# Three schedule edits in a fused two-block model kernel: LayerNorm scale and bias on VectorE, a shallower attention loop, an earlier table store

### What does this kernel compute?

```python
def layer_norm(x, g, b):
    mu = jnp.mean(xf, axis=-1, keepdims=True)
    var = jnp.mean(jnp.square(xf - mu), axis=-1, keepdims=True)
    y = (xf - mu) * lax.rsqrt(var + LN_EPS) * g + b

def dsa_mixer(x, w_in, kv_norm_g, kidx_ln_g, kidx_ln_b, w_out, rel_bias):
    ...                       # 16 heads, 256 queries in two blocks of 128, top 64 keys chosen by an indexer
    logits = jnp.einsum('bthc,btjc->bthj', qb, kv_sel) * (KV_LATENT ** -0.5)
    logits = logits + bias    # bias = rel_bias[bucket(t - s)]
    logits = jnp.where(valid, logits, -jnp.inf)
    p = jax.nn.softmax(logits, axis=-1)
    o = jnp.einsum('bthj,btjc->bthc', p, kv_sel)
    return o @ w_out

def second_block(x, ...):
    for i in range(2):        # i = 0: short convolution, i = 1: dsa_mixer
        m = short_conv_mixer(...) if i == 0 else dsa_mixer(...)
        x = layer_norm(DEEPNORM_ALPHA * x + m, ln1_g[i], ln1_b[i])
        f = hier_moe(x, ...)  # 64 experts
        x = layer_norm(DEEPNORM_ALPHA * x + f, ln2_g[i], ln2_b[i])
```

### What does the change do?

The diff has three parts.

1. LayerNorm: VectorE now applies gain and bias too. It alternates between multiplying tile k by the reciprocal and a tensor_scalar (multiply, add) for tile k-1. ScalarE's Identity activations go. The attention's high-part copy on ScalarE now waits for a mark that VectorE sets when its attention part begins.
2. Attention loop: VectorE normalises unit n-1 instead of n-2 in turn n, TensorE transposes n-1 instead of n-2 and multiplies values for n-2 instead of n-3, and ScalarE copies n-2 instead of n-3 and a finished head one turn earlier. The buffer LG2 has two places instead of three, PR2 three instead of four.
3. Table store: the 8 stores are issued together in layer 0's mixer, behind the decay exponentials and ahead of the first gate tile, instead of one in each of the last 8 steps of the feed-forward behind that mixer.

```diff
@@ scalar, layer_norm
-            def layer_norm(b, gain, bias, i):
+            def layer_norm(b):
                 ...
                 deviation(RS[:, 0:SEQ], b + 1, "eps_ln", SEQ, std_ready)
-                for k in range(KD):
-                    at = i * KD + k
-                    st.need(x_scaled)
-                    st.done(A(X2[:, k, :], R2[:, k, :], ACT.Identity, scale=small(gain)[:, at:at + 1],
-                              bias=small(bias)[:, at:at + 1]), x_tile)
@@ vector, layer_norm
                 then(v.reciprocal(RS[:, 0:SEQ], RS[:, 0:SEQ]))
-                for k in range(KD):
-                    st.done(TT(R2[:, k, :], R2[:, k, :], RS[:, 0:SEQ], ALU.mult), x_scaled)
+                for k in range(KD + 1):
+                    if k < KD:
+                        st.done(TT(R2[:, k, :], R2[:, k, :], RS[:, 0:SEQ], ALU.mult))
+                        scaled = st.last
+                    if k > 0:
+                        at = i * KD + k - 1
+                        dve.wait_ge(*before)
+                        st.done(TS(X2[:, k - 1, :], R2[:, k - 1, :], small(gain)[:, at:at + 1],
+                                   small(bias)[:, at:at + 1], ALU.mult, ALU.add), x_tile)
+                    before = scaled
@@ scalar, attention
-                act.wait_ge(x_tile, x_at["attention"])
+                st.need(x_made)
@@ tensor, attention loop
-                for n in range(len(units) + 3):
+                for n in range(len(units) + 2):
                     if n + 1 < len(units):
                         scores(n + 1)
-                    if 2 <= n < len(units) + 2:
-                        turn_rows(n - 2)
-                    if n >= 3:
-                        values(n - 3)
+                    if 1 <= n <= len(units):
+                        turn_rows(n - 1)
+                    if n >= 2:
+                        values(n - 2)
@@ scalar, attention loop
-                    if 3 <= n < len(units) + 3:
-                        m, t = n - 3, units[n - 3][1]
+                    if 2 <= n < len(units) + 2:
+                        m, t = n - 2, units[n - 2][1]
                         copy(PT2[:, m % 2, 0:t + 1, :], ...
-                    if n >= 4 and units[n - 4][1] == 1:
+                    if n >= 3 and units[n - 3][1] == 1:
@@ vector, attention loop
-                        lg = LG2[:, n % 3, 0:ns]
+                        lg = LG2[:, n % 2, 0:ns]
                         ...
-                    if n >= 2:
-                        m = n - 2
+                    if n >= 1:
+                        m = n - 1
                         ...
                         st.need(a2d)
                         st.done(v.reciprocal(ST2[:, r, 3:4], ST2[:, r, 2:3]))
@@ scalar, ffn and mixer
-                    if bias_rows and f >= NF - COPIES:
-                        store_bias_rows(f - NF + COPIES)
...
                 st.done(A(DEC, BC[:, :, 63:256:64], ACT.Exp), a2d)
+                if l == 0:
+                    store_bias_rows()
                 for g in range(QUARTERS_FIRST // 4):
                     gate_tile(l, g)
```

More of the change, by code:

```diff
@@ L382, in build_model @@
         xa_ready, o_made = sem("attention_input_high_ready"), sem("head_output_ready")
-        x_at = {"attention": 3 * KD, "end": 5 * KD}
-        x_scaled = sem("scaled_tile")
+        x_at = {}
         h_loaded, norm_loaded, small_loaded = sem("h_loaded"), sem("norm_constants_loaded"), sem("smalls_loaded")
@@ L478, in build_model @@
         BIAS0, BIAS1 = a(NH2, P), a(NH2, SEQ)
-        RL, LG2, PR2, PT2, M8, ST2 = a(2, SEQ), a(3, SEQ), a(4, SEQ), a(2, 2, P), a(8), a(8, 4)
+        RL, LG2, PR2, PT2, M8, ST2 = a(2, SEQ), a(2, SEQ), a(3, SEQ), a(2, 2, P), a(8), a(8, 4)
         a = Arena()
@@ L956, in turn_rows @@
                     turns(2 + n % 2, "act", None,
-                          [(bank[2 + n % 2][:, s * P:(s + 1) * P], PR2[:, n % 4, s * P:(s + 1) * P])
+                          [(bank[2 + n % 2][:, s * P:(s + 1) * P], PR2[:, n % 3, s * P:(s + 1) * P])
                            for s in range(t + 1)])
@@ L1193, in layer_norm, with ffn @@
                 deviation(RS[:, 0:SEQ], b + 1, "eps_ln", SEQ, std_ready)
-                for k in range(KD):
-                    at = i * KD + k
-                    st.need(x_scaled)
-                    st.done(A(X2[:, k, :], R2[:, k, :], ACT.Identity, scale=small(gain)[:, at:at + 1],
-                              bias=small(bias)[:, at:at + 1]), x_tile)
[L1200 to L1206, removed]
+            def ffn(first=False, dense_next=False, next_gain=None, n=T):
                 if first:
@@ L1261, in last_tiles, with store_bias_rows @@
                     warm(ACT.Sqrt)
+            def store_bias_rows():
+                for c in range(COPIES):
+                    n = P // COPIES
+                    dst = table_dram[:, c * n * PITCH:(c + 1) * n * PITCH].rearrange("h (p x) -> h p x", x=PITCH)
+                    src = BROW[c * NH2:(c + 1) * NH2, :].unsqueeze(1).to_broadcast([NH2, n, ROW])
+                    act.dma_start(dst[:, :, 0:ROW], src).then_inc(tbl_w, 16)
             def gate_tile(l, g):
@@ L1389, in attention @@
                 units = [(h, t) for h in range(NH2) for t in range(2)]
-                for n in range(len(units) + 4):
+                for n in range(len(units) + 3):
                     if n < len(units):
@@ L1394, in attention @@
                         st.need(d2a)
-                        st.done(A(PR2[:, n % 4, 0:ns], LG2[:, n % 3, 0:ns], ACT.Exp,
+                        st.done(A(PR2[:, n % 3, 0:ns], LG2[:, n % 2, 0:ns], ACT.Exp,
                                   scale=-1.0, bias=ST2[:, n % 8, 1:2], accum_out=ST2[:, n % 8, 2:3]), a2d)
-                    if 3 <= n < len(units) + 3:
-                        m, t = n - 3, units[n - 3][1]
+                    if 2 <= n < len(units) + 2:
+                        m, t = n - 2, units[n - 2][1]
                         copy(PT2[:, m % 2, 0:t + 1, :], 2 + m % 2,
                              bank[2 + m % 2][:, 0:P * (t + 1)].rearrange("p (a b) -> p a b", b=P), a2p)
-                    if n >= 4 and units[n - 4][1] == 1:
-                        h = units[n - 4][0]
+                    if n >= 3 and units[n - 3][1] == 1:
+                        h = units[n - 3][0]
                         st.need(bank_full["act"][4 + h % 2])
@@ L1449, in _ @@
                 mixer(l)
-                ffn(dense_next=True, next_gain=3 * KD if l == 0 else None, n=T if l == 0 else SEQ,
-                    bias_rows=(l == 0))
+                ffn(dense_next=True, next_gain=3 * KD if l == 0 else None, n=T if l == 0 else SEQ)
             rms_norm(SEQ)
             convolution()
-            layer_norm(0, "ln1g", "ln1b", 0)
+            layer_norm(0)
             experts(0)
-            layer_norm(4, "ln2g", "ln2b", 0)
+            layer_norm(4)
             attention()
-            layer_norm(4, "ln1g", "ln1b", 1)
+            layer_norm(4)
             experts(1)
-            layer_norm(4, "ln2g", "ln2b", 1)
+            layer_norm(4)
         @block.vector
@@ L1505, in normed, with layer_norm @@
                                 ALU.mult, ALU.mult), s)
-            def layer_norm(b):
+            def layer_norm(b, gain, bias, i):
                 st.need(bank_full["dve"][b])
@@ L1737, in attention @@
             def attention():
+                mark(x_made)
                 st.need(bank_full["dve"][0])
@@ L1777, in attention @@
                 units = [(h, t) for h in range(NH2) for t in range(2)]
-                for n in range(len(units) + 2):
+                for n in range(len(units) + 1):
                     if n < len(units):
@@ L1797, in attention @@
                                                        accum_out=ST2[:, s, 1:2]), d2a)
-                    if n >= 2:
+                    if n >= 1:
                         dve.wait_ge(*inverse)
-                        st.done(TS(PR2[:, m % 4, 0:ms], PR2[:, m % 4, 0:ms], ST2[:, r, 3:4], None, ALU.mult), d2p)
+                        st.done(TS(PR2[:, m % 3, 0:ms], PR2[:, m % 3, 0:ms], ST2[:, r, 3:4], None, ALU.mult), d2p)
                 for k in range(KD):
@@ L1953, in _ @@
             convolution()
-            layer_norm(0)
+            layer_norm(0, "ln1g", "ln1b", 0)
             experts(0)
-            layer_norm(4)
+            layer_norm(4, "ln2g", "ln2b", 0)
+            x_at["attention"] = st.sent[x_tile]
             attention()
-            layer_norm(4)
+            layer_norm(4, "ln1g", "ln1b", 1)
             experts(1)
-            layer_norm(4)
+            layer_norm(4, "ln2g", "ln2b", 1)
+            x_at["end"] = st.sent[x_tile]
         @block.gpsimd
```

### Where does the old version spend its time?

One profiled execution on the slowest core, in us unless ns is written; L12 is line 12 of the kernel. 1 busy time (PEld: TensorE's weight loads), 2 busy tenths in 40 slices (PEclk: granted clock), 3 DMA queues, 4 the chain that ended last, 5 costly groups with the idle time before them and its releaser, 6 DMA issues.

```text
span 2772.0 us, 46738 instructions
## 1 busy us (share of the span) xinstructions
PE 2573.4 (93%) x18898; PEld 2053.6 (74%) x18898; DVE 994.6 (36%) x2374; ACT 839.6 (30%) x1448; POOL 902.2 (33%) x373
## 2 busy tenths in 40 slices
PE   7999999999999999999989799999988879999997
PEld 7997667999999766799989555555567675555554
DVE  3411533543442153354245432332324533232233
ACT  4331312444443131254433222121123632212112
POOL 6870002788788200178867000000015330000000
PEclk9999989999999999999999899999998989999999
DMA  7545312556554532145554799999963159999996
GB/s 237 173 149 139 121 31 73 163 174 198 185 183 147 139 113 61 61 152 185 173 143 129 323 417 421 421 421 421 421 218 113 41 207 370 422 421 421 421 421 263
DMA packets 287879, 644.01 MB, mean 232 GB/s; under 512 B 35584, under 2 KB 209792, under 8 KB 238336
## 3 DMA queue, kind: packets, MB, share of 16 engines
q1 hardware_dynamic: 284672, 635.79, 62.0%
q10 hardware_dynamic: 2176, 3.15, 0.6%
q0 software_dynamic: 896, 3.15, 0.4%
HBM read 637.85 MB, written 4.19 MB: 232 GB/s over the span
## 4 chain that ended last, share of the span: by engine, by line
PE 81%; DMA 10%; DVE 6%; ACT 2%; issue 1%; SPq 0%; POOL 0%; DVEq 0%; ACTq 0%
PE bank L559 37%; PE bank L523 10%; DMA wring<-in_exp_w 9%; PE bank L1089 7%; PE bank L1067 6%; PE bank L653 5%; PE bank L1100 3%; PE bank L1046 3%; PE bank L1059 3%; PE bank L741 1%; PE bank L592 1%; DVE ARENA L1916 1%; PE bank L814 1%; DVE XN_rounded L1525 1%; PE bank L533 1%
## 5 line engine op out<-in xcount | busy, mean ns | idle before, releaser
L1971 POOL TENSOR_TENSOR wring_rounded<-wring,wring_rounded 128x1024 fp32r<-128x1024 f32 (+1 forms) x336 | 873.7, 2613 | 323.4 <-ACT wring_rounded L1160 322.9
L559 PE MATMUL bank<-SQ_rounded,wring_rounded 128*128 128x272 f32 (+1 forms) x3456 | 648.5, 288 | 28.8 <-POOL wring_rounded L1971 17.9
L559 PEld LDWEIGHTS bank<-SQ_rounded,wring_rounded 128*128 128x128 f32 x3456 | 545.3, 191 | 31.0 <-POOL wring_rounded L1971 13.9
L559 PE MATMUL bank<-XN_rounded,wring_rounded 128*128 128x272 f32 (+1 forms) x1728 | 497.2, 288 | 0.0
L1160 ACT ACTIVATE wring_rounded<-wring 128x1024 fp32r<-128x1024 f32 (+1 forms) x336 | 374.8, 1116 | 351.2 <-PE bank L559 345.7
L559 PE MATMUL bank<-ARENA_rounded,wring_rounded 128*128 128x272 f32 (+1 forms) x3456 | 438.1, 289 | 9.5 <-DVE ARENA_rounded L1733 4.2
L559 PEld LDWEIGHTS bank<-ARENA_rounded,wring_rounded 128*128 128x128 f32 x3456 | 433.5, 191 | 12.6 <-DVE ARENA_rounded L1733 4.4
L559 PEld LDWEIGHTS bank<-XN_rounded,wring_rounded 128*128 128x128 f32 x1728 | 329.8, 191 | 0.1
L1089 PE MATMUL bank<-wring,ARENA 128*32 128x512 f32 x2048 | 246.3, 598 | 40.3 <-DVE ARENA L1916 30.2
L1432 ACT ACTIVATE ARENA<-bank 128x512 f32<-128x512 f32 x128 | 76.4, 597 | 671.6 <-PE bank L1089 671.6
L1067 PE MATMUL bank<-ARENA 64*128 64x256 f32 x2048 | 255.8, 390 | 1.6 <-ACT ARENA L1424 1.6
(11 more groups left out here) (242 smaller groups left out, 2448.0 us busy)
## 6 DMA issues: line engine op xcount, KB each, us to landing
wring<-in_exp_w SPq DMA_DIRECT2D x256, 1024.0 KB, 18.0
ARENA<-in_exp_w SPq DMA_DIRECT2D x128, 1024.0 KB, 16.5
wring<-in_ffn_w_gate SPq DMA_DIRECT2D x44, 1024.0 KB, 5.5
wring<-in_ffn_w_up SPq DMA_DIRECT2D x44, 1024.0 KB, 8.1
wring<-in_ffn_w_down SPq DMA_DIRECT2D x32, 1408.0 KB, 6.2
wring<-in_w_in SPq DMA_DIRECT2D x14, 2048.0 KB, 7.8
wring<-in_conv_w_in SPq DMA_DIRECT2D x24, 512.0 KB, 5.3
wring<-in_attn_w_in SPq DMA_DIRECT2D x5, 2048.0 KB, 7.7
```

Of the source, the lines that this page charges most:

```text
L559: ins = nc.tensor.matmul(o, rounded(a_[:, k, cols]), rounded(x), start=(start and k == 0 and j == 0), stop=(stop and k == len(tiles) - 1 a ...
L1971: st.done(nc.gpsimd.tensor_tensor(rounded(low), low, part(high), ALU.subtract), wl_ready)
```

### How long did it take before?

| | before |
|---|---|
| median of 3 runs | 2779.67 us (2773.82 to 2780.14) |
| profiled execution, its time / its span | 2773.82 us / 2772.0 us |
| PE (TensorE matmul) busy | 2573.4 us, 93% |
| PEld (weight load) busy | 2053.6 us, 74% |
| DVE (VectorE) busy | 994.6 us, 36% |
| ACT (ScalarE) busy | 839.6 us, 30% |
| POOL (GpSimd) busy | 902.2 us, 33% |
| chain that ended last | PE 81%, DMA 10%, DVE 6%, ACT 2%, issue 1% |

### What did the forecast say?

The prediction had TensorE busy 93% of the span, waiting at the changed places for short chains between engines. LayerNorms about 2 us, loop net 0, stores 0 to 1 us with up to 1 us back: about +2 on 2779.7, so 2781.5 us, range 2774 to 2789.

### Faster or slower?

Run time went up by 0.94%.

The changed kernel takes 2796.82 us (median of 16 runs, 2787.81 to 2801.89). The kernel before, in 16 runs among them, takes 2768.63 us (2754.03 to 2784.40). The ratio is 1.0094 with a 95% interval of [1.0077, 1.0111]: slower by about 26 us (0.0094 x 2768.63), clear of the noise. (The two medians themselves differ by 28.2 us.) (The 2779.67 us ahead of the prediction are the median of three early runs, high in the same spread.)

The account below looks back on a forecast made before the run.

Parts of the forecast that it names:

- no measurable change: Whole kernel: the time stays within 0.3% of the kernel before, at 2781.5 us; chance 0.79.
- net zero: Attention loop: longer copy and values product, about 1 us over 16 heads, offset by about 1 us from less drain.
- the turn less: End of the attention loop: the shallower pipeline has one turn of drain less, giving about 1 us back.
- The strongest other side: Attention loop: period grows to 3.2 us, 8 us over 16 heads, about 2790 us with LayerNorms; slower by over 0.3%: 0.14.

### Why was the prediction wrong?

It forecast no measurable change, 2781.5 us, two above the early median, in a range of 2774 to 2789 us. The kernel takes 2796.82 us, 0.94% or about 26 us more than before.

**The main cause is the attention loop, whose period grew from 2.70 to 3.50 us per head.** With the loop changed alone, the stretch of the attention grew from 178.65 to 189.23 us, and the kernel by 12.9 us at equal granted clock (that is, its runs lie so far above the line of the kernel before's own runs, which falls by 2.75 us for each 0.001 of mean granted clock). The whole change costs 17.4 us by the same measure. The raw ratios alone don't rank the causes: +0.30% [0.01, 0.59] for the loop, +0.38% [0.12, 0.65] for the moved stores. The prediction had found the right cycle (exponential, copy, values, scores, bias, mask, exponential) and called its change net zero: 1 us more over 16 heads, 1 us back at the end. Two steps failed:

- *A collision that it did not look for.* Making the pipeline one turn shallower moves each finished head's copies from a turn that begins with a 256-key unit to one that begins with a 128-key unit. GpSimd's subtraction, which these copies release, then starts 0.11 us ahead of VectorE's 256-key mask, and 13 of the 16 masks take 0.89 instead of 0.42 us. With GpSimd's start moved one turn later and nothing else, the mask took 0.41 us, the period fell from 3.50 to 3.04 us, and the attention stretch by 8.2 us, of which 6.1 us between the first and the last 256-key mask. So the collision is worth 0.46 us per head, some 6 of the 26 us within the loop; at equal clock the kernel's cost fell by 8.8 us. Nothing in the diff touches GpSimd. The Trainium skill, SBUF — State Buffer, section "Who interferes with whom", states that "A DVE instruction with two SBUF inputs contends with a GpSimd instruction that reads SBUF". By that rule, the mask (two SBUF tensors) should contend and the bias (one from PSUM) should not; the traces agree, with 0.89 us for the mask beside GpSimd and 0.42 us for the bias beside it.
- *A term mis-sized.* The prediction said that the copy and the values product in the cycle become those of a 256-key unit and priced this at 0.05 us per head. The rows give 0.33 us: exponential to bias is 2.11 us instead of 1.78 us. With GpSimd out of the way, the loop from its first to its last 256-key mask still takes 45.06 us instead of 40.81 us. The whole attention stretch is then only 2.4 us longer (181.05 against 178.65 us): it is 0.6 us shorter ahead of the first mask and 1.2 us shorter behind the last. How much of that is the turn less, and how much is clock, is not shown.

**The second cause is the burst of eight stores.** The prediction took the 0.32 us that an issue cost when the stores were some 6 us apart and multiplied it by eight: 2.6 us on ScalarE, 0 to 1 us for the kernel. That step failed. Issued back to back, single issues took up to 3.88 us, ScalarE stood for 7.9 us, and its gate tile, which frees a bank, let TensorE stand for 5.4 us; TensorE then ran 7.1 us at a granted clock of 0.50, that is 1.2 GHz, which costs some 3.5 us more (half of 7.1 us, an estimate). The mixer went from 249.81 to 258.22 us. The stores moved alone gave 256.28 us; one in each of eight turns of the same mixer gave 249.83 us, the old time; the burst in a stretch with idle DMA engines held ScalarE for 14.8 us and gave 256.68 us. So what costs is the burst, not the weight load beside it. (Without the burst this mixer took 241.6 to 249.8 us in six traces, by its granted clock, so the waits are the firmer evidence.) The granted clock was 1.00 in the 24 us before the standstill. The Trainium skill, TensorE: Matmul & The Clock Gate, section "The HAM clock gate", says that an array left idle falls back to 1.2 GHz; by that rule the half clock belongs to the stall, and the trace agrees, with 0.50 behind it.

**The LayerNorm was sized right in its sum, not in its parts.** The prediction said that the first tile comes as early as before and the last one 0.4 to 0.6 us later in each of four, 2 us in all. The first tile reached TensorE 1.23 us after the first multiply (before 1.20 us). The last LayerNorm cost 0.9 us, since the stores of the result wait for the last tile. The three inner ones cost 0.3 us or less: their stages changed by +0.29, -0.04 and +0.33 us, which is within the scatter of such stages. Alone the change measured 1.7 us at equal clock.

**The strongest other side** was put at a period of 3.2 us, from ScalarE's copies adding to a serial chain of exponential, reciprocal and mask, and 2790 us. The direction came true, but by another way, which is luck: the chain that ended last still runs through copy, values, scores, bias and mask, and with GpSimd out of the way its period is 3.04 us.

**What stays open.** At equal clock the full change costs 17.4 us, near the 19.3 us that the parts cost alone (12.9 + 4.7 + 1.7). The rest of the 26 us comes with a lower granted clock: a median of 0.965 against 0.970, at 2.75 us per 0.001. Part is the 3.5 us at half clock behind the standstill. The kernels with the burst ran at clocks up to 0.966 in 29 of 42 runs, the other variants in 11 of 42, the kernel before in 18 of 61. That points at the burst, but it isn't the only thing that lowers the clock: layer 1's mixer, in which no kernel differs, took 242.9 us at a granted clock of 0.96 in the kernel before and 252.7 us at 0.93 in four traces, two of them of kernels without the burst (spaced stores, LayerNorm alone). The 5.2 us by which that mixer grew in the changed kernel come with a granted clock of 0.94 instead of 0.96; why the clock there differs from execution to execution is not known.

### What carries over to other kernels?

When a software pipeline is made shallower or deeper, write down for one period what each engine runs at the same time, GpSimd too: a change of one turn can push an instruction off the path onto one that sets the period; here moving a single mark undid it. Don't multiply the issue time of one DMA by a count when spaced issues become a burst: the engine that issues them can be held, and everything behind it in its list with it. Where the times of a kernel spread with the granted clock, compare at equal clock before a difference of some tenths of a per cent is explained, and check a stage of one trace against a stage whose code did not change.

### What did the runs show of the hardware that I had not expected?

- VectorE's mask with two SBUF inputs took 0.89 us instead of 0.42 us when GpSimd's 0.72 us subtraction had started 0.11 us before it. The bias instruction, with one input from PSUM, kept its 0.42 us beside the same subtraction.
- A burst of eight stores of 384 KB from 16 partitions holds the issuing engine longer where the DMA engines are idle (14.8 us, the third issue 3.20 us) than right behind a weight load of 2 MB (7.3 us, the first five issues 0.36 to 0.54 us each). I have no explanation for this order.
- A standstill of TensorE of 5.4 us was followed by 7.1 us at a granted clock of 0.50; one of 4.8 us, with the stores moved alone, by a stretch of 6.8 us at 0.77.
- A stage with the same code, layer 1's mixer, took 242.9 us at a granted clock of 0.96 and 252.7 us at 0.93.
